# Skip term of the S5 state-space layer moved from VectorE to two diagonal matmuls a group, with z copied out by ScalarE, an earlier second K set and later bulk loads and casts

**Profiler page.** The page is one execution under the profiler, slowest core; times in us unless marked ns, Lnnn a source line. Parts: engine busy times, 40 slices in busy tenths (PEclk is TensorE's granted clock), DMA queues, the critical chain, the costliest instruction groups (busy, mean ns, idle before and its releaser), DMA issues.

```text
span 2633.7 us, 40871 instructions; the slowest of 8 cores (2607.1 to 2633.7 us)
## 1 busy us (share of the span) xinstructions
PE 2433.4 (92%) x12781; PEld 1201.1 (46%) x12992; DVE 1531.1 (58%) x2445; ACT 809.4 (31%) x1630; POOL 439.9 (17%) x630
## 2 busy tenths in 40 slices
PE   4867889886989989999999999999999999999998
PEld 2434668743444434444444444444444444444443
DVE  5555778465888678777777320007888877710003
ACT  5533433464666532222222000003222222200002
POOL 0133666531222100000000000000000000010002
PEclk9988989988999999999999999999999999999999
DMA  9674534553787966554545765537889744564447
GB/s 270 141 121 91 112 78 84 122 155 114 182 209 190 232 126 144 96 92 82 95 81 94 158 133 104 101 70 158 167 177 182 154 89 84 91 118 77 77 76 263
DMA packets 235007, 341.75 MB, mean 130 GB/s; under 512 B 163760, under 2 KB 172336, under 8 KB 213168
## 3 DMA queue, kind: packets, MB, share of 16 engines
q0 software_dynamic: 32400, 173.09, 37.5%
q1 hardware_dynamic: 202400, 166.05, 23.2%
HBM read 406.13 MB, written 63.96 MB: 178 GB/s over the span
## 4 chain that ended last, share of the span: by engine, by line
PE 76%; DVE 9%; issue 5%; DMA 5%; ACT 3%; SPq 1%; DVEq 0%; POOLq 0%; ACTq 0%; POOL 0%
PE ps L656 39%; PE ps L682 23%; PE ps L453 4%; PE ps L442 3%; PE ps L621 2%; PE ps L464 2%; PE ps L555 1%; DMA KT.72_114<-Kst.52_94 1%; DMA xt.30_72<-x 1%; DVE ast.25_67 L1047 1%; DMA hnT.152_194<-hn.151_193 1%; DVE hn.151_193 L1106 1%; DVE ast.24_66 L1047 1%; ACT hn.151_193 L1581 1%; DVE Ab.148_190 L1087 1%
## 5 line engine op out<-in xcount | busy, mean ns | idle before, releaser
L1214 DVE TENSOR_TENSOR hf.243_285<-ps,gpo.198_240 128x512 f32<-128x512 f32 x16 | 11.1, 692 | 249.9 <-ACT junk.153_195 L1629 236.6
L656 PE MATMUL ps<-hnT.152_194,wsm.159_201 128*128 128x512 bf16 x517 | 120.1, 379 | 1.2 <-DVE wsm.159_201 L1151 0.6
L656 PE MATMUL ps<-hnT.152_194,wsm.160_202 128*128 128x512 bf16 x518 | 120.5, 379 | 0.5
L656 PE MATMUL ps<-hnT.152_194,wsm.162_204 128*128 128x512 bf16 x517 | 120.2, 379 | 0.6
L656 PE MATMUL ps<-hnT.152_194,wsm.161_203 128*128 128x512 bf16 x518 | 120.3, 379 | 0.5
L1629 ACT ACTIVATE ps<-ps 128x512 f32<-128x512 f32 x32 | 18.6, 582 | 293.5 <-DVE ev.184_226 L1207 142.3
L1151 DVE TENSOR_TENSOR wsm.162_204<-raw.158_200 128x1024 bf16<-128x1024 bf16 x110 | 74.7, 682 | 47.6 <-PE ps L682 47.6
L1629 ACT ACTIVATE junk.153_195<-ps 128x512 bf16<-128x512 f32 x16 | 9.6, 597 | 255.7 <-PE ps L682 255.7
L656 PEld LDWEIGHTS ps<-hnT.152_194,wsm.159_201 128*128 128x128 bf16 x528 | 51.4, 98 | 63.3 <-issue 1.7
L656 PEld LDWEIGHTS ps<-hnT.152_194,wsm.160_202 128*128 128x128 bf16 x528 | 51.7, 98 | 62.3
L656 PEld LDWEIGHTS ps<-hnT.152_194,wsm.162_204 128*128 128x128 bf16 x528 | 51.7, 98 | 62.3
(11 more groups left out here) (1453 smaller groups left out, 6084.0 us busy)
## 6 DMA issues: line engine op xcount, KB each, us to landing
raw.155_197<-w_gate POOLq DMA_DIRECT2D x22, 1024.0 KB, 8.1
raw.156_198<-w_up POOLq DMA_DIRECT2D x22, 1024.0 KB, 8.0
raw.158_200<-w_gate POOLq DMA_DIRECT2D x22, 1024.0 KB, 9.0
raw.157_199<-w_up POOLq DMA_DIRECT2D x22, 1024.0 KB, 9.2
woscr<-w_o POOLq DMA_DIRECT2D x16, 512.0 KB, 7.3
xr.146_188<-x SPq DMA_DIRECT2D x8, 1024.0 KB, 6.0
xr.147_189<-x SPq DMA_DIRECT2D x8, 1024.0 KB, 6.1
hscr<-xr.146_188 SPq DMA_DIRECT2D x8, 1024.0 KB, 4.9
```

What stands on the lines that cost most here:

```text
L656: mi = mm(ps[:, (2 + p) % 8, :], lhsT=lhs[:, c, :], rhs=rhs[:, c, :], start=(c == 0), stop=(c == 7))
```

**Old kernel.**

| what | value |
|---|---|
| time, median of 3 runs (lowest to highest) | 3027.84 us (2626.75 to 3047.72) |
| the profiled execution's own time | 2635.28 us |
| its span, slowest core (all cores) | 2633.7 us (2607.1 to 2633.7) |
| TensorE busy | 2433.4 us, 92% |
| VectorE busy | 1531.1 us, 58% |
| ScalarE busy | 809.4 us, 31% |
| GpSimd busy | 439.9 us, 17% |
| mean granted clock of the cores | 0.972 to 0.980 |

**Reference program.**

```python
def hybrid_mixer(xn, positions, w_in, ...):
    proj = jnp.einsum('bld,de->ble', xn, w_in)          # q, k, v, u
    q, k, v, u = jnp.split(proj, ...)
    attn = sliding_window_attention(rotary(q), rotary(k), v, sinks)
    y = s5_ssm(u.reshape(B, L, 64, 16), ...)
    z = gelu(y)
    ssm = z * sigmoid(z @ w_glu + b_glu)
    return concat([rms_norm(attn), rms_norm(ssm)]) @ w_o

def s5_ssm(u, ...):                                      # 64 groups of 16 channels, 64 complex states
    ...                                                  # s = scan of Lambda_bar, Bbar u
    y = (einsum('blgn,gpn->blgp', s_re, c_re)
         - einsum('blgn,gpn->blgp', s_im, c_im)
         + d_skip * uf)                                  # the skip term
    return y
```

**Modification.**

1. The skip term `d_skip * u`. ScalarE writes four 128x128 bf16 tiles a slot: the identity scaled by the high and the low bf16 part of d_skip, for two groups (`skip_tiles`). `ssm_out` multiplies them with `uring` into the same PSUM sums, two more matmuls of 256 columns a group. VectorE's `z_out` (two instructions a slot) is gone; ScalarE's `z_evac` copies both groups out with one 128x512 instruction. All waits on `v_z` become waits on `a_z`.
2. K set 1 is made in the opening (`prep(1, 0)` after projection group 13), and not in slot 3; K set 2 in slot 4, and not 6, with its VectorE part one slot earlier. ScalarE's `prep_k` goes ahead of the slot's first copies, not behind them.
3. On GpSimd's queue the first two loads of projection weights inside the slots move from slots 2 and 4 to 5 and 8, the 16 casts of w_o from slots 1 to 16 to 9 to 24, and the four of w_glu from slots 17 to 23 to 26 to 29.
4. In the opening ScalarE's `x_stat` runs one tile further ahead of `x_evac`.

```diff
-PREP_C = {2: (2, 3)}
-PREP_PE = {3: 1, 6: 2}
+PREP_C = {2: (1, 2)}
+PREP_PE = {4: 2}
...
     def ssm_out(q, ks):
...
             if q >= 1:
-                te.wait_ge(v_z, 2 * q)
+                te.wait_ge(a_z, q)
             te.wait_ge(a_ks, ks)
+            te.wait_ge(a_dg, 4 * q + 4)
...
                 mm(ps[:, 6 + par, 0:256], lhsT=KT[:, 4 * par + q4, :], rhs=U[:, g8 + par, :], start=True, stop=False)
+                for part in range(2):
+                    mm(ps[:, 6 + par, 0:256], lhsT=dg[:, 2 * par + part, :], rhs=U[:, g8 + par, :], start=False, stop=False)
...
             for n in range(11, 16):
                 u_group(n)
+                if n == 13:
+                    prep(1, 0)
...
-            def z_out(q):                                # VectorE
-                for par in range(2):
-                    stt(out=zst[b8 % 2][:, g8 + par, :], in0=uring[b8 % 3][:, g8 + par, :],
-                        scalar=sm[:, C_DSK + g:C_DSK + g + 1], in1=ps[:, 6 + par, 0:256], op0=ALU.mult,
-                        op1=ALU.add).then_inc(v_z, 1)
...
+            def skip_tiles(q):                           # ScalarE
+                if q == 0:
+                    se.wait_ge(v_c, 11)
+                else:
+                    se.wait_ge(p_so, q)
+                for par in range(2):
+                    g = 2 * q + par
+                    act(out=dg[:, 2 * par, :], in_=identb[:, :], func=AF.Copy,
+                        scale=sm[:, C_DSK + g:C_DSK + g + 1]).then_inc(a_dg, 1)
+                    act(out=dg[:, 2 * par + 1, :], in_=identb[:, :], func=AF.Copy, scale=dlo[:, g:g + 1]).then_inc(a_dg, 1)
+
+            def z_evac(q):
+                se.wait_ge(p_so, q + 1)
...
+                act(out=zst[b8 % 2][:, g8:g8 + 2, :], in_=ps[:, 6:8, 0:256], func=AF.Copy).then_inc(a_z, 1)
...
             for S in range(32):                          # ScalarE
+                if S in PREP_PE:
+                    prep_k(PREP_PE[S])
                 for i in HALF[2 * S]:
                     evac(i)
-                if S in PREP_PE:
-                    prep_k(PREP_PE[S])
...
                 for i in HALF[2 * S + 1]:
                     evac(i)
+                if S > 0:
+                    z_evac(S - 1)
+                skip_tiles(S)
                 if S + 1 < 32:
                     tab_b(S + 1)
...
-                if S == 2:                               # GpSimd
+                if S == 5:
                     load_h(0, 4, 16)
-                if S == 4:
+                if S == 8:
                     load_h(1, 5, 16)
...
-                if 1 <= S <= 16:
-                    cast_wo(S - 1)
-                if S in (17, 19, 21, 23):
-                    cast_glu((S - 17) // 2)
+                if 9 <= S <= 24:
+                    cast_wo(S - 9)
+                if S in (26, 27, 28, 29):
+                    cast_glu(S - 26)
```

More of the change, by code:

```diff
@@ L293, in build_nc @@
         sv = [sb("sv", PR + 29952 + 128 * i, [128, 32], F32) for i in range(12)]
+        dg = sb("dg", PR + 31488, [128, 4, 128], BF16)
+        dlo = sb("dlo", PR + 32512, [128, 64], F32)
+        dhi = sb("dhi", c1 + 2496, [128, 64], BF16)
         RO = SO + 32 * KB
@@ L397, in build_nc @@
             sem("p_" + n) for n in ("xt", "pj", "bu", "rot", "so", "kp", "zc", "gl", "ss", "sc", "av", "op", "pr", "dn")]
-        (v_c, v_xs, v_xe, v_pv, v_prep, v_rt, v_ms, v_pa, v_scan, v_q, v_z, v_ra, v_qr, v_gm, v_wo, v_mx, v_sev, v_ad, v_ab,
+        (v_c, v_xs, v_xe, v_pv, v_prep, v_rt, v_ms, v_pa, v_scan, v_q, v_ra, v_qr, v_gm, v_wo, v_mx, v_sev, v_ad, v_ab,
          v_xr, v_xc, v_ws, v_cv, v_hd, v_dn, v_ep, v_rs) = [sem("v_" + n) for n in (
-             "c", "xs", "xe", "pv", "prep", "rt", "ms", "pa", "scan", "q", "z", "ra", "qr", "gm", "wo", "mx", "sev", "ad",
+             "c", "xs", "xe", "pv", "prep", "rt", "ms", "pa", "scan", "q", "ra", "qr", "gm", "wo", "mx", "sev", "ad",
              "ab", "xr", "xc", "ws", "cv", "hd", "dn", "ep", "rs")]
-        (a_xq, a_xe, a_pv, a_rt, a_pe, a_ks, a_ty, a_ts, a_tb, a_zg, a_th, a_sq, a_ex, a_se, a_an, a_os, a_hr, a_cp, a_si,
+        (a_xq, a_xe, a_pv, a_rt, a_pe, a_ks, a_ty, a_ts, a_tb, a_z, a_dg, a_zg, a_th, a_sq, a_ex, a_se, a_an, a_os, a_hr, a_cp, a_si,
          a_dn, a_ep) = [sem("a_" + n) for n in (
-             "xq", "xe", "pv", "rt", "pe", "ks", "ty", "ts", "tb", "zg", "th", "sq", "ex", "se", "an", "os", "hr", "cp",
+             "xq", "xe", "pv", "rt", "pe", "ks", "ty", "ts", "tb", "z", "dg", "zg", "th", "sq", "ex", "se", "an", "os", "hr", "cp",
              "si", "dn", "ep")]
@@ L476, in prep @@
                     te.wait_ge(a_pv, 6)
+                if b == 1:
+                    te.wait_ge(a_ks, 2)
                 if zs > 0:
-                    te.wait_ge(v_z, zs)
+                    te.wait_ge(a_z, zs)
                 CL = CLs[b % 3]
@@ L536, in zconv @@
                 if b == 0:
-                    te.wait_ge(v_z, 64)
+                    te.wait_ge(a_z, 32)
                 for h in range(2):
@@ L692, in tensor_program @@
                     prep(0, 0)
-            ks = 2
             for n in range(11, 16):
                 u_group(n)
+                if n == 13:
+                    prep(1, 0)
+            ks = 4
             u_group(16)
@@ L703, in tensor_program @@
                 if S in PREP_PE:
-                    prep(PREP_PE[S], 2 * (S - 1))
+                    prep(PREP_PE[S], S - 1)
                     ks += 2
@@ L764, in consts @@
                 ve.memset(cap(pick, 0, [[16, 128], [5, 4]]), 1.0 / 1024).then_inc(v_c, 1)
+                ve.tensor_copy(out=dhi[:, :], in_=sm[:, C_DSK:C_DSK + 64]).then_inc(v_c, 1)
+                ve.wait_ge(v_c, 10)
+                tt_(out=dlo[:, :], in0=sm[:, C_DSK:C_DSK + 64], in1=dhi[:, :], op=ALU.subtract).then_inc(v_c, 1)
             ARA, AIA = sm[:, C_ARA:C_ARA + 32], sm[:, C_AIA:C_AIA + 32]
@@ L950, in back @@
                 tt_(out=qb[:, :, :], in0=Rb[:, :, :], in1=tabB[q % 2][:, 1:3, :], op=ALU.mult).then_inc(v_q, 1)
-            def z_out(q):
[L953 to L956, removed]
-                for par in range(2):
-                    g = 2 * q + par
-                    stt(out=zst[b8 % 2][:, g8 + par, :], in0=uring[b8 % 3][:, g8 + par, :],
-                        scalar=sm[:, C_DSK + g:C_DSK + g + 1], in1=ps[:, 6 + par, 0:256], op0=ALU.mult,
-                        op1=ALU.add).then_inc(v_z, 1)
             def fills():
@@ L1272, in vector_program @@
                 cosines(2 * S)
-                if S > 0:
-                    z_out(S - 1)
                 for b in range(2, 8):
@@ L1286, in vector_program @@
             sums(63)
-            z_out(31)
             rope_a(48)
@@ L1494, in tab_b @@
                 act(out=tb_[:, 0, :], in_=k[:, :], func=AF.Sin, scale=-TWO_PI, bias=pih[:, :]).then_inc(a_tb, 1)
+            def skip_tiles(q):
[9 more added lines that the diff above has]
+            def z_evac(q):
+                b8, g8 = q // 4, 2 * (q % 4)
+                se.wait_ge(p_so, q + 1)
+                if q % 4 == 0 and b8 >= 2:
+                    se.wait_ge(d_zs[b8 % 2], 16 * (b8 // 2))
+                act(out=zst[b8 % 2][:, g8:g8 + 2, :], in_=ps[:, 6:8, 0:256], func=AF.Copy).then_inc(a_z, 1)
             def gelu(b):
@@ L1499, in gelu @@
                     if b == 0 and h == 0:
-                        se.wait_ge(v_z, 64)
+                        se.wait_ge(a_z, 32)
                     if b == 6 and h == 0:
@@ L1649, in scalar_program @@
                 x_evac(tt - 1)
+            x_stat(5)
+            x_evac(4)
             for n in range(11):
-                x_stat(5 + n)
-                x_evac(4 + n)
+                if n < 10:
+                    x_stat(6 + n)
+                x_evac(5 + n)
                 if n == 1:
@@ L1657, in scalar_program @@
                     prep_k(0)
-            x_evac(15)
             u_evac(11)
@@ L1668, in scalar_program @@
             tab_y(2)
-            for i in range(14, 19):
+            u_evac(14)
+            prep_k(1)
+            for i in range(15, 19):
                 u_evac(i)
             for S in range(32):
+                if S in PREP_PE:
+                    prep_k(PREP_PE[S])
                 for i in HALF[2 * S]:
                     evac(i)
-                if S in PREP_PE:
-                    prep_k(PREP_PE[S])
                 if S == 6:
@@ L1688, in scalar_program @@
                 rope_evac(48 + 2 * tt)
+                if tt == 0:
+                    z_evac(31)
                 rope_evac(49 + 2 * tt)
@@ L1996, in load_u @@
                 if b8 >= 3:
-                    sy.wait_ge(v_z, 8 * (b8 - 2))
+                    sy.wait_ge(a_z, 4 * (b8 - 2))
                 dma(out=uring[b8 % 3][:, :, :],
@@ L2001, in store_z @@
             def store_z(b8):
-                sy.wait_ge(v_z, 8 * b8 + 8)
+                sy.wait_ge(a_z, 4 * b8 + 4)
```

(1 more changed line is left out.)

**Forecast.** TensorE was taken to set the order of the slots, though often idle up to about 400 us. From 2630 us, -20 - 9 - 6 + 14 + 4 = -17 us gave 2612 us, range 2585 to 2645 us.

**After the run.** About level: a run takes 0.49% more time than it did.

| what | before | changed |
|---|---|---|
| time, median of 5 runs (lowest) | 2630.03 us (2625.97) | 2641.78 us (2639.28) |
| ratio of changed to before, with 95% interval | | 1.0049 [1.0033, 1.0065] |
| span of the profiled execution, slowest core | 2633.7 us | 2638.1 us |
| TensorE busy, matmuls | 2433.4 us, 12781 | 2460.0 us, 13120 |
| VectorE busy | 1531.1 us | 1504.9 us |

A forecast was written before the change was run, and what follows sets the result against it.

The forecast's parts named there:

- moved work: In the slots, K set 1 made in the opening (-20 us) and the K set copied out before a filler's copy (-9 us).
- VectorE relieved of two instructions a slot: TensorE's waits for skip instructions in K preparation (4.5 us and more) and for the scan (11.5 us) shorten, together 6 us.
- 128 more matmuls: Four 256-column matmuls a slot on TensorE, 0.11 us each: +14 us, in full after 400 us, partly hidden in idle slots.
- ScalarE's copies and tiles in the way: One copy and four small ones a slot on ScalarE; outputs wait where the next slot begins without a filler: +4 us.
- K set 1 made in the opening takes the whole stop of 20 us off: In slot 5 the output matmuls no longer wait 20.3 us for the DMAs of K set 1: -20 us.
- 9 for K copies: Of 14.3 us TensorE waited for K sets copied out of PSUM behind a filler's copy, some 9 us come back.
- The strongest way to the other side: In-order ScalarE's late rotary copy delays output copy, skip tiles, tables: 1.5 us in 32 slots, +48 us, about 2660; no separate chance.
- What follows the slots only shifts: After the slots comes a chain on TensorE, which should only shift in time; no size given.

**Why the prediction was wrong.**

The forecast was 2612 us, 17 us or 0.65% faster. Measured were 2641.78 us against 2630.03, slower by 0.49% [0.33%, 0.65%]. **The main cause is the place of the new ScalarE work in that engine's order.** Every slot, four small copies (skip tiles) and an output copy were put behind the second copy of a projection piece, just ahead of the copy of the next K set that TensorE waits for. With the five moved forward, to where ScalarE otherwise waits for GpSimd or TensorE, the same kernel measured 0.9979 of the time before, where it had been 1.0049: 18 us for their place alone. In the profiled executions the slots became 17 us shorter by it (309.5 to 292.1 us, means of the cores), 14 us of which TensorE had been idle.

Point by point, by ratios to the kernel before (the matmuls are priced with the five instructions moved forward; taken out of the changed kernel as it is, they gave 6 us back, since they partly hide behind ScalarE's stops):

| part | forecast | measured |
|---|---|---|
| moved work (K set 1 in the opening, K copy first, later loads and casts) | -29 us | -18 us (0.993, that part alone) |
| VectorE relieved of two instructions a slot | -6 us | 0 us (0.9932 against 0.993), with ScalarE's five in their better place |
| 128 more matmuls | +14 us | +12 us (0.9979 less 0.9932) |
| ScalarE's copies and tiles in the way | +4 us | +18 us (1.0049 less 0.9979) |
| sum | -17 us | +12 us, measured +13 us |

- *K set 1 made in the opening takes the whole stop of 20 us off.* The stop did vanish from TensorE's waits. The gain in time is smaller: the moved work alone, with the skip term left on VectorE, gave 18 us where 29 were booked (20 for the stop and 9 for K copies), 11 less. Two things were wrong in the reading. The waits were taken from the slowest core, where TensorE waited 34.6 us for K sets in the slots; the mean of the eight cores was 26.9 us, and 6.0 us with the work moved, so 21 us went. And waits were added up as if each that goes left none behind: the wait for VectorE's skip instructions grew from 9 to 14 us in the mean, and the slots begin 2 us later, as the set is now prepared ahead of them. Up to the end of slot 7 the slots took 69.3 us against 84.5 before.
- *VectorE's relief shortens the K preparation's wait and the scan's.* Not in the time. With everything but the matmuls changed, and ScalarE in the better order, the time is that of the moved work alone. TensorE's waits for skip instructions, 14 us, are gone there, but it waited 9 us more for K copies and 4.5 us more for the scan (means of the cores). How much of that is VectorE's relief and how much ScalarE's new work was not run apart. VectorE had been busy 223.7 of 312.7 us in the slots.
- *128 matmuls at 0.11 us, 14 us, in full after 400 us.* Right, 12 us. In the last eight slots, where TensorE never stops, each slot is 0.4 us longer (9.3 to 9.7 us). The Trainium skill, in "TensorE: Matmul & The Clock Gate", section "Back-to-back issue gap", gives for a single matmul at the full clock a gap of columns over 2.4 GHz and 2.5 ns more, 109 ns for 256 columns; the trace agrees, with 0.11 us from one to the next.
- *ScalarE's new work costs 4 us, in slots that begin without a piece.* This term is the step that failed, and it decided the sign. That case was seen rightly (slot 1 grew from 5.7 to 8.8 us; it is 6.2 with the five instructions moved), but the six slots with a K preparation were left out of it; the preparation's wait for the output banks was even booked as getting shorter, since VectorE has less to do, while the banks were now emptied by ScalarE. That wait went from 8.5 to 28.1 us. There TensorE goes out to ScalarE twice, to have the banks emptied and to have the K set copied, and both errands now ran behind tiles and tables. The prediction had moved the K copy ahead of the slot's first pieces and booked 9 us for it, without asking what stands ahead of it in the slot before.
- *The strongest way to the other side* was the right mechanism, ScalarE working in order, and gave it 48 us; it was 18. Of the ways it named (held output banks, tiles, tables), the held banks came first. Moving the output copy alone brought nothing: the wait for the banks fell from 28 us to 2 and the time stayed at 1.0048, since the wait for the K copy took its place, 25 us against 5. The 18 us came only when the four tiles were moved too; the tiles alone were not tried.
- *What follows the slots only shifts.* Right: the changed kernel was 7.6 us late at the end of the slots and 8.5 us at the end, means of the cores in the profiled executions.

**What to carry to other kernels.**

An engine that is busy for a third of the span, or half of a stage, can still be the one that decides, where another engine goes to it and back within a step. Before adding work to an in-order engine, write down its order for one step, mark where it waits for others, and put new work there and never between two things that the critical engine waits for. A wait's releaser names the last instruction of a queue and not the one to move: removing 26 us of the two largest waits here, 28 us in sum, brought nothing. The Trainium skill, in "Perfetto Trace Analysis", section "Optimization Strategy", says to find the semaphore behind a gap and to make its dependency start sooner. Here that held when all five instructions of the queue were moved; with one of them alone the gap went on to the next semaphore. And a stop is to be read on all cores before it is booked, with what stands in its place where it is missing: the stop of 20.3 us on the slowest core was none on two others, but those waited 17 us two slots later, released by another engine that had itself waited for DMAs.

**What the runs showed of the hardware.**

- A ScalarE copy of 128x128 bf16 with a scale is listed with 0.40 us, but the next begins after 0.29 us; one of 128x512 out of PSUM is listed with 0.59 us, the next begins after 0.47 to 0.49. A quarter of the elements costs more than half of the time, so four tiles a slot (1.2 us) were dearer than the output copy itself.
- The same 16 matmuls of 512 columns took 3.62 us in slot 5 and 5.53 us in slot 4 of the changed kernel, right after the stops of 1.0 and 3.0 us at its K preparation. The timeline rows (start, duration):

```profile
176.21 0.84 PE L489 MATMUL ps<-CL.73_115,Bh.46_88 64*16 64x128 bf16 x16 [0.95 <-ACT zst.118_160 L1512]
180.03 0.27 PE L533 MATMUL ps<-uring.98_140,KT.74_116 128*128 128x256 bf16 x1 [2.99 <-ACT Kst.52_94 L1464]
...
183.57 5.53 PE L445 MATMUL ps<-xnT.1_43,ws.9_51 128*128 128x512 bf16 x16
...
189.37 3.62 PE L445 MATMUL ps<-xnT.1_43,ws.9_51 128*128 128x512 bf16 x16
```

By window, the granted clock (third value from the end) was 0.65 in the first and 1.00 in the second:

```profile
183.57:189.10 5.53, 5.53 (x20) 2.21 (x19) 1.29 (x2) 0.00 (x0) 0.00 (x0) 0.65 0.08 13
189.37:193.00 3.63, 3.63 (x20) 1.73 (x18) 1.65 (x4) 3.54 (x10) 0.00 (x0) 1.00 0.50 173
```

In the clock records it is at one of two levels, 1.2 and 2.4 GHz, and stood at 1.2 from 180.6 to 187.5 us. These stops of TensorE were thus paid twice, once as idle time and once in the matmuls behind them.
- The eight small DMAs of K set 1 landed 9 to 30 us after their issue while casts of w_o and weight loads were in the queues (the kernel before, slowest core, 150 to 210 us), and K sets 2 and 3 landed 2 to 3 us after theirs in the same stretch where most of these were moved to later slots. The spread over the cores is wide: on two cores of the kernel before K set 1 landed after 8 to 11 us, and K set 2 took up to 16. With the bulk transfers as before and the skip term changed, K set 1 landed within 5 to 12 us on all eight cores, so the bulk transfers alone do not fix the time.
